# A decoder layer on eight cores: where the stores of y stand in SyncE's order, and the order of the second norm's steps

### What is the reference?

```python
x1 = layer_norm(ALPHA * x + mixed @ w_o, ln1_g, ln1_b)
hid = jnp.square(jax.nn.relu(x1 @ w_up))
x2 = layer_norm(ALPHA * x1 + hid @ w_down, ln2_g, ln2_b)
...
def layer_norm(x, g, b):
    mu = jnp.mean(x, axis=-1, keepdims=True)
    var = jnp.mean(jnp.square(x - mu), axis=-1, keepdims=True)
    return (x - mu) * lax.rsqrt(var + LN_EPS) * g + b
...
# each sample sequence's cache is returned moved on by 8 positions
new_kv = kv_all[:, -min(window, w + t_len):]
```

### What does the change do?

SyncE's program puts the store of tile tt ahead of the place of ("d", 7, tt+3) in FM, in front of the copy that may stand there; the last three follow at the end. Before, all seventeen stood behind the last copy. COPY_US goes from 7.0 to 7.7, which moves the copies' places further apart. In the second norm VectorE takes (X1 - mean) * gamma in one operation in place, and then the reciprocal; ScalarE multiplies by it into yst; the offset is no longer computed. GpSimd adds beta for tiles 0 to 14, VectorE for 15 and 16, after the loop.

```diff
--- before.py
+++ after.py
@@ -184,7 +184,7 @@
                      "hs us uu c0 cv yc cst ust "
                      "d_wco d_wao d_wg0 d_wg1 sg mx sgs mxs gf "
                      "d_wo d_xf0 d_xf1 d_xf2 d_lnt wod bn sq rc ap gm bt xb x1e "
-                     "d_wup0 d_wup1 d_wdn0 d_wdn1 rl sqd sqa acc d_yst0 d_yst1 d_yst2 d_yst3").split():
+                     "d_wup0 d_wup1 d_wdn0 d_wdn1 rl sqd sqa acc bl d_yst0 d_yst1 d_yst2 d_yst3").split():
             S[name] = es.enter_context(nc.semaphore("s_" + name))
         B = Banks()

@@ -306,7 +306,7 @@
             return out + fill[at:]

         SAM_FROM, SAM_TAIL = 14.0, 30.0
-        MIX_COPIES, COPY_US = 50, 7.0
+        MIX_COPIES, COPY_US = 50, 7.7
         COST = {"qk": 3.5, "v": 0.9, "kp": 3.5, "vp": 0.9, "c": 5.2, "c0": 0.3, "ct": 0.2}

         L = []
@@ -1109,7 +1109,9 @@
         def act_y(tt):
             if tt >= 4:
                 act.wait_ge(S["d_yst%d" % (tt % 4)], 16 * (tt // 4))
-            act_norm(NT + tt, X1[tt], yst[tt % 4])
+            act.wait_ge(S["rc"], 2 * NT + tt + 1)
+            act.wait_ge(S["gm"], NT + tt + 1)
+            act.activation(yst[tt % 4], X1[tt], AF.Copy, scale=lns[(NT + tt) % 4][:, 14:15]).then_inc(S["ap"], 1)

         def act_out():
             for x in FM:
@@ -1454,19 +1456,21 @@
                             dve.wait_ge(S["acc"], DNN["d", 5 if G == 7 else G - 1, tt, hf])
                             dve.tensor_tensor(X1[tt][:, cs], ps[B.bank(key)][:, :], X1[tt][:, cs], ALU.add).then_inc(S["acc"], 1)
                     if G == 7:
-                        if tt > 0:
-                            dve_scale(NT + tt - 1)
                         dve.wait_ge(S["acc"], DNN["d", G, tt, 1])
                         dve_stats(NT + tt, X1[tt])
-                        if tt == 2:
+                        if tt == 0:
                             dve.wait_ge(S["d_lnt"], 64)
-                        if tt > 1:
-                            dve_gamma(NT + tt - 2, yst[(tt - 2) % 4])
-            dve_scale(NT + NT - 1)
-            for tt in (NT - 2, NT - 1):
-                dve_gamma(NT + tt, yst[tt % 4])
+                        l = lns[(NT + tt) % 4]
+                        dve.wait_ge(S["bn"], 3 * (NT + tt) + 3)
+                        dve.scalar_tensor_tensor(X1[tt], X1[tt], l[:, 12:13], lnt[:, 0, :], ALU.subtract, ALU.mult).then_inc(S["gm"], 1)
+                        dve.wait_ge(S["sq"], NT + tt + 1)
+                        dve.reciprocal(l[:, 14:15], l[:, 14:15]).then_inc(S["rc"], 1)
+            for tt in range(POOL_Y, NT):
+                dve.wait_ge(S["ap"], NT + tt + 1)
+                dve.tensor_tensor(yst[tt % 4], yst[tt % 4], lnt[:, 1, :], ALU.add).then_inc(S["bl"], 1)

         KPN = (128, 512, 256)
+        POOL_Y = NT - 2

         def pool_program():
             pool_w(0)
@@ -1549,8 +1553,8 @@
                     pool.wait_ge(S["mm"], B.end(("d", G - 2, NT - 1, 1)))
                 pool_dn(G)
             pool.wait_ge(S["d_lnt"], 64)
-            for tt in range(NT):
-                pool.wait_ge(S["gm"], NT + tt + 1)
+            for tt in range(POOL_Y):
+                pool.wait_ge(S["ap"], NT + tt + 1)
                 pool.tensor_tensor(yst[tt % 4], yst[tt % 4], lnt[:, 1, :], ALU.add).then_inc(S["bt"], 1)

         def pool_w(n):
@@ -1699,12 +1703,13 @@
             for j in range(2):
                 sp.dma_start(out=lnt[:, j, :], in_=lnp[2 + j].partition_broadcast(128)).then_inc(S["d_lnt"], 16)
             for x in FM:
+                if x[0] == "d" and x[1] == 7 and x[2] >= 3:
+                    sp_y(x[2] - 3)
                 if x in FMC:
                     copy_at(B.end(x if x[0] == "u" else x + (0,)) - 1, 3)
             assert not left
-            for tt in range(NT):
-                sp.wait_ge(S["bt"], NT + tt + 1)
-                sp.dma_start(out=y_o[tt * 128:(tt + 1) * 128, :], in_=yst[tt % 4]).then_inc(S["d_yst%d" % (tt % 4)], 16)
+            for tt in range(NT - 3, NT):
+                sp_y(tt)
             nvo = len(VO)
             for s in range(3):
                 sp.wait_ge(S["d_cpy%d" % s], 16 * len(range(s, len(COPIES), 3)))
@@ -1716,6 +1721,13 @@
             sp.wait_ge(S["d_csts"], 16)
             for s in range(4):
                 sp.wait_ge(S["d_yst%d" % s], 16 * len(range(s, NT, 4)))
+
+        def sp_y(tt):
+            if tt < POOL_Y:
+                sp.wait_ge(S["bt"], NT + tt + 1)
+            else:
+                sp.wait_ge(S["bl"], tt - POOL_Y + 1)
+            sp.dma_start(out=y_o[tt * 128:(tt + 1) * 128, :], in_=yst[tt % 4]).then_inc(S["d_yst%d" % (tt % 4)], 16)

         def sp_tb(bi):
             t0, n = BLOCKS[bi]
```

### What does the profiler show before the change?

How to read it: one execution, slowest core, us unless ns; L and a number is a source line. 1 busy time by engine, 2 the same in 40 slices (tenths; PEclk the granted TensorE clock), 3 DMA queues, 4 the chain that set the end, 5 groups by cost and what they waited for, 6 DMA issues and landing times.

```text
span 1286.8 us, 22500 instructions; the slowest of 8 cores (1268.8 to 1286.8 us)
## 1 busy us (share of the span) xinstructions
PE 1124.2 (87%) x7256; PEld 573.9 (45%) x7256; DVE 701.0 (54%) x1233; ACT 448.9 (35%) x908; POOL 267.1 (21%) x248
## 2 busy tenths in 40 slices
PE   4989998875787786999999898999999999989593
PEld 1647674452343342444544444444444444434241
DVE  2454557733665753534537875736455463726287
ACT  0214454453233332332423667041322314033242
POOL 4453323301322332000001443000000000002144
PEclk9999999997887887999999999999999999999797
DMA  9966767899959749979985752999999999999722
GB/s 160 189 125 156 165 159 130 182 176 195 164 115 177 134 89 166 159 141 159 168 156 170 212 148 56 147 161 165 163 161 161 160 161 164 165 161 161 204 98 115
DMA packets 59284, 199.50 MB, mean 155 GB/s; under 512 B 6338, under 2 KB 18882, under 8 KB 53668
## 3 DMA queue, kind: packets, MB, share of 16 engines
q0 software_dynamic: 17344, 70.82, 38.4%
q1 hardware_dynamic: 26768, 103.31, 36.5%
q10 hardware_dynamic: 15060, 23.93, 6.3%
HBM read 249.12 MB, written 106.89 MB: 277 GB/s over the span
## 4 chain that ended last, share of the span: by engine, by line
DMA 41%; PE 37%; DVE 8%; issue 5%; ACT 5%; POOL 2%; ACTq 0%; DVEq 0%; SPq 0%; POOLq 0%
DMA kv2048s<-c 30%; PE ps L604 17%; PE ps L638 4%; PE ps L868 3%; PE ps L885 3%; PE ps L848 2%; PE ps L755 2%; DMA osc<-arena 2%; DMA k2048p<-arena 2%; DMA arena<-wao 2%; PE ps L662 2%; DMA knew<-arena 2%; DMA arena<-kv 1%; ACT arena L997 1%; ACT arena L1103 1%
## 5 line engine op out<-in xcount | busy, mean ns | idle before, releaser
L604 PE MATMUL ps<-arena 128*128 128x512 bf16 (+3 forms) x1824 | 351.2, 349 | 41.3 <-DMA arena<-xmt 19.7
L604 PEld LDWEIGHTS ps<-arena 128*128 128x128 bf16 x1824 | 162.1, 101 | 219.5 <-issue 87.5
L868 PE MATMUL ps<-arena 128*128 128x512 bf16 (+1 forms) x1280 | 244.6, 350 | 14.0 <-ACT arena L1144 12.8
L885 PE MATMUL ps<-arena 128*128 128x512 bf16 x1088 | 240.0, 381 | 6.7 <-DMA arena<-wdn 3.8
L868 PEld LDWEIGHTS ps<-arena 128*128 128x128 bf16 x1280 | 115.6, 99 | 137.8 <-issue 20.0
L1144 ACT ACTIVATE arena<-ps 128x512 f32<-128x512 f32 (+1 forms) x160 | 82.3, 529 | 249.7 <-PE ps L868 249.2
L1455 DVE TENSOR_TENSOR arena<-ps,arena 128x512 f32<-128x512 f32 x204 | 139.7, 690 | 49.5 <-PE ps L885 25.9
L885 PEld LDWEIGHTS ps<-arena 128*128 128x128 bf16 x1088 | 106.2, 98 | 134.5 <-issue 10.0
L1443 DVE TENSOR_TENSOR arena<-arena 128x512 bf16<-128x512 f32 (+1 forms) x80 | 50.9, 636 | 176.5 <-ACT arena L1144 176.5
L997 ACT ACTIVATE arena<-ps,arena 128x256 bf16<-128x256 f32 x192 | 75.3, 475 | 112.5 <-DVE arena L1258 99.8
L1358 DVE TENSOR_TENSOR arena<-ps,arena 128x512 f32<-128x512 f32 x64 | 41.4, 686 | 100.9 <-PE ps L755 87.5
(11 more groups left out here) (133 smaller groups left out, 1108.9 us busy)
## 6 DMA issues: line engine op xcount, KB each, us to landing
kv2048s<-c SPq DMA_DIRECT2D x64, 1020.0 KB, 24.9
arena<-kv POOLq DMA_DIRECT2D x24, 1024.0 KB, 18.2
kv512s<-c SPq DMA_DIRECT2D x16, 1008.0 KB, 13.2
arena<-xm ACTq DMA_DIRECT2D x17, 512.0 KB, 6.2
y<-arena SPq DMA_DIRECT2D x17, 512.0 KB, 2.6
arena<-wup POOLq DMA_DIRECT2D x8, 1024.0 KB, 21.4
arena<-wdn POOLq DMA_DIRECT2D x8, 1024.0 KB, 20.2
osc<-arena ACTq DMA_DIRECT2D x16, 264.0 KB, 7.9
```

Source lines behind the costliest of these rows:

```text
L604: m = pe.matmul(ps[B.bank(key)][:, 0:n], w[:, kc, :], xsrc[:, kc, tok], start=(kc == 0), stop=(kc == KC - 1))
L868: m = pe.matmul(ps[B.bank(x)][:, 0:n], wup_t[G % 2][:, kc, fi * 128:(fi + 1) * 128], x1B[bi][:, kc, :], start=(kc == 0), stop=(kc == KC - 1))
L885: m = pe.matmul(ps[B.bank(key)][:, :], hid[sl % 2][bi][:, fi, tt % 4 * 128:tt % 4 * 128 + 128], wdn_t[sl % 2][:, fi, hf * 512:(hf + 1) * 512],
```

### How fast was the old version?

| | |
|---|---|
| Median of three timed runs | 1282.12 us |
| The profiled execution's own time | 1287.8 us |
| Span of its slowest core, core 3 | 1286.8 us |
| Spans of cores 0 to 7 | 1269.6, 1283.8, 1275.0, 1286.8, 1268.8, 1284.5, 1285.1, 1269.9 us |
| Granted TensorE clock of cores 3 and 0 | 0.946 and 0.957 |
| PE busy in core 3 | 1124.2 us, 87% |
| VectorE, ScalarE, GpSimd busy | 701.0, 448.9, 267.1 us |
| Core 3 from 1180 to 1200 us: PE busy, DMA share | 20.00 us, 0.98 |
| Core 3 from 1200 to 1214 us: PE busy, granted clock, DMA share | 1.17 us, 0.68, 0.90 |
| Core 3 from 1220 to 1258 us: PE busy, DMA share | 38.00 us, 0.24 |
| Core 3 from 1258 us to the end: PE busy, VectorE busy | 7.21 us, 22.14 us |
| Core 0, PE L868 waiting for ScalarE L1144, once, after 1180 us | 5.9 us |

### What was predicted before the run?

TensorE was taken to bound the stage up to about 1200 us, with VectorE setting the pace in the last tiles. 12.8 + 2.4 + 2.7 + 9.4 = 27.3 us off 1282.1 gave 1254.8, predicted as 1255 us, between 1249 and 1264.

### Did it help?

New time over old: 0.9876, so faster.

The changed kernel takes 1265.92 us (median of four runs, 1263.38 to 1270.59) against 1282.01 us for the kernel before (four runs): the ratio is 0.9876, 95% interval 0.984 to 0.9911. It is faster by 16.1 us, where 27 were forecast, and lies outside the range of 1249 to 1264 us. One run of the kernel before on the second chip of the experiments, 1394.06 us, was a slow one, with a lower clock on one die, and is left out of every comparison.

A forecast was written before the change was run, and what follows sets the result against it.

The forecast's parts named there:

- 15.2 us for the first: Last stage, store part: 12.8 us from TensorE's pause going and 2.4 us from the slow matmuls after it.
- 12.1 us for the second: Last tiles and tail, norm part: 2.7 us of TensorE's wait for VectorE and 9.4 us behind the last down product.
- The pause goes because the first stores land before ScalarE wants their buffers: Last stage: first stores of y issued around 1185 us land before ScalarE wants their buffers, removing TensorE's 12.8 us pause.
- The 1201 us: Last stage: the approximate time at which ScalarE was said to want the buffers of y's first stores.
- strongest way to the other side: Stores land over 20 us late behind copies, pause 25 us or more, tail gain lost: about 1290 us; slower given 0.02.
- 12.8 us for the pause: Core 3, after about 1200 us: TensorE's standstill of 12.83 us, waiting through ScalarE for y's first store, would go.
- 2.4 us for the slow restart: Core 3, sixteen matmuls after the pause: 6.07 us where such a group took 3.62 us; the excess would go.
- granted clock of 0.68: Core 3, after the pause: the clock level the forecast gave as reason for the slow group of sixteen matmuls.
- The base: Whole kernel: 27.3 us read off core 3 was subtracted from the time of 1282.1 us, giving 1254.8 us.
- 2.7 us of TensorE waiting for VectorE would go: Before the last down product: dropping the offset operation, about 1 us a tile, would remove TensorE's 2.74 us wait.
- 9.4 us off the tail: Behind the last down product: 18.9 us would become about 9.5 us, with sum and statistics counted at 3 us.
- stores "among the copies": SyncE's queue: first stores of y would be issued around 1185 us, with copies still running to some 1220 us.

### Why the direction was right and the size wrong

The main cause of the measured gain is that most of TensorE's pause in the last stage is gone, because the stores of y no longer wait behind the last cache copy. With the store part alone (order and spacing of the copies) the kernel took 1272.78 us against 1283.67 us, and the stretch from the output projection on fell from 598.3 to 585.5 us. The second cause is the shorter chain behind the last down product, 10.7 us for 18.8. With the norm part alone the kernel took 1278.51 us. The two parts gained 12.8 and 9.3 us in the stretch, against 20.9 us for the whole, and 10.9 and 5.2 us in the timed runs, against 16.1 us. The forecast had 15.2 us for the first and 12.1 us for the second.

Point by point:

- **The pause goes because the first stores land before ScalarE wants their buffers.** This is the step that failed. In the first profile of the changed kernel ScalarE still waited for a store on five of eight cores, for 3.2 to 11.6 us. No core paused ahead of an up piece all the same, as TensorE had work left: on every core of every run that did pause, the pause was ScalarE's wait less 13.8 us (less 13.9 us with the new norm). The 1201 us given as the time at which ScalarE wants the buffers is when TensorE ran out of work (1200.88 us); ScalarE had stood idle since 1185.06 us and had all but the buffer at 1188.28 us. And the stores didn't come early enough on all cores. When the changed kernel was run again on another chip, four cores of eight paused, for 2.0 to 8.8 us. The kernel's time is the slowest core's, so a pause that is left there counts in full: their stretches took 584.5 to 587.4 us, the others' 576.5 to 579.4 us. Their first stores landed 516.6 to 519.5 us after the start of the stretch, the others' 504.8 to 508.4 us. The reason is a late issue and not a slower landing: on the core that paused 8.8 us the store's data were ready at 1157.64 us, and SyncE issued it at 1181.74 us, since the copies that stand ahead of it each wait for an earlier one to land. The forecast named slow landings behind copies in flight as its strongest way to the other side, but priced it as an all-or-nothing case at 1290 us; a pause was left in part. By the first profile of the changed kernel alone the gain would have been read as 24.0 us (1286.8 to 1262.8 us).
- **12.8 us for the pause and 2.4 us for the slow restart.** That was core 3, the core with the longest pause of eight; the others paused for 4.6 to 11.5 us. With the store part alone the median core's stretch gained 12.8 us for both together, 2.4 us less than the 15.2 counted, and the timed median gained 10.9 us. The granted clock of 0.68 given for the slow restart is a mean that is mostly of the pause itself; over the 6.07 us of the slow group it was 0.59.
- **The base.** The terms were read in an execution that ran 5.7 us above the timed median, from its slowest core, and were taken off the median. The mean span of all cores and runs is the steadier figure: it fell from 1274.4 us (17 runs) to 1257.5 us (4 runs, taken at another time), which is 16.9 us, and by 16.5 us on the other chip, where the timed median fell by 14.7 us.
- **2.7 us of TensorE waiting for VectorE would go.** It went from 2.74 to 2.10 to 2.29 us, so 0.5 us instead of 2.7. The small offset operation did go, but the gamma operation takes 1.61 us in these tiles where the old one took 1.20 us, which gives back much of the 1 us, and VectorE still needs 4.95 us a tile (5.2 before) against TensorE's 4.35. A fifth of the operation goes to GpSimd's add beside it: with that add cut to eight columns it took 1.28 us and the wait fell to 1.12 to 1.31 us. The Trainium skill, "SBUF — State Buffer", section "Who interferes with whom", says that a VectorE instruction with two SBUF inputs contends with a GpSimd instruction that reads SBUF. The trace agrees: 1.61 us with the full add, 1.28 us without.
- **9.4 us off the tail.** Measured 8.1 us (18.8 to 10.7). The chain was the one forecast; sum and statistics took 3.7 us instead of the 3 counted, and gamma, reciprocal and the hand-overs the rest. The norm's order is worth 6.4 us of it and the two betas on VectorE 1.7 us: with the betas back on GpSimd 12.4 us followed the last down product.
- **The spacing of the copies was passed over.** The forecast spoke of stores "among the copies" as if the order gave that. With the spacing back at 7.0 and the order as changed, the kernel took 1276.18 us, every core paused again (0.8 to 13.3 us), and the first store went out at 1194.34 us, behind the last copy. In the stretch that is 586.8 us against 589.0 us with the norm part alone, so the order brings most of its gain only together with the wider spacing. The spacing without the order was not run. An estimate from the traces: the last copy of the changed kernel went out 512 to 515 us after the start of the stretch, and the first store of the kernel before 500 to 517 us after it, so stores put behind that last copy would hardly go out earlier than before.

The corrected terms sum up to what the first profile shows: from core 3 before (601.1 us) to the median after (577.4 us) it is 23.7 us, and the 27.3 of the forecast less 2.2 us (TensorE's wait) and 1.3 us (tail) is 23.8 us. The way from there to the timed 16.1 us is the pause that is left on some cores and the choice of core and execution; how the 7.6 us divide between the two isn't shown, since the timed runs have spans but no traces.

Also open: why a core reaches the stage late (674 to 687 us before, 669 to 689 us in the two profiles of the changed kernel), why SyncE fell further behind with the copies on some cores, and why the norm part alone gained 5.2 us in the timed runs where its stretch gained 9.3 us. The new order lengthens a pause by making VectorE wait as well (21.34 us idle on one core) and TensorE a second time (1.3 to 4.0 us), which is part of it and is already in the stretch.

### What carries over to other kernels?

When a store stands behind bulk copies in the program of one engine, changing its place in the order isn't enough: look at when that engine gets to it, as each copy ahead may itself have to wait for an earlier one to land. Here three copies were in flight ahead of the first store on most cores before and after; what removed the pause was that the store went out some 20 us earlier, with three of the 96 copies behind it. Compare the store's landing with the time at which the engine that sets the pace runs out of work, not with the time at which the buffer is first wanted (here ScalarE could wait 13.8 us before TensorE paused), and do so on every core. Read a pause on every core, and take its price from the middle of them; the slowest core of the profile before had the longest pause of all, and after the change another core was the slowest. An operation made longer on the engine that sets the pace gives back what the one it replaces had cost.

### What did the runs show of the hardware?

- A 512 KB store took 2.7 us from issue to landing with nothing ahead of it (the median of one core's seventeen), and 22.46 us behind three 1020 KB copies in flight that the same engine had issued. The Trainium skill, "DMA: Bandwidth & Descriptors", section "Queues, rings and completion order", says that on each DMA engine descriptors are consumed in ring order; the trace fits this, as the store landed at 1204.20 us, 2.0 us behind the last of the three copies (1202.22 us).
- After each of three pauses the first group of sixteen matmuls was slow: 6.07 us after 12.83 us of idle time, 5.13 us after 8.76 us, 5.19 us after 12.09 us, where such a group takes 3.62 us without a pause. The granted clock was 0.85 from 1205 to 1220 us on the core that paused 8.76 us, a mean of its two levels, 2.4 GHz (1.00) and 1.2 GHz (0.50), and 1.00, the upper level throughout, at that time on a core that didn't pause. Before that the engine had stood idle for the length of the pause.
- The cores of one execution reached the same matmul 12 to 17 us apart in the profiles before and after, and which core was last changed from one execution to the next.
